# Two thirds of a recurrent layer's norm and projections moved into the expert stage ahead of it

## The edit

While the expert stage of layer 0 works on its last two tiles (from slot 80 of the last but one), it also normalises the first four tiles (256 context and 256 latent tokens) for layer 1, transposes them, and makes the ten recurrent and ten gate projections for them. Their weight blocks are loaded there, and once more in the recurrent stage, which does the same for the two remaining tiles alone. The choices for the last tile are made at twice the rate before. The room is that of the query weights, shared by both stages. The projections take PSUM from the experts' output, which has one buffer instead of two; its reading moves from slot 6 to slot 1 of the next tile in both expert stages. Scale and shift of the norm are applied by ScalarE in the transposed copy, from columns loaded once.

```diff
+class Early:                                  # the room shared by both stages
+    def load(self, sp, io, mod_dram, sem):
+        for s in range(2):
+            sp.dma_start(self.scol[:, s, :], mod_dram[s, 1, 1].rearrange("(c p) -> p c", p=P), allow_slow_non_contiguous=True).then_inc(sem, 16)
+            sp.dma_start(self.bcol[:, s, :], mod_dram[s, 1, 0].rearrange("(c p) -> p c", p=P), allow_slow_non_contiguous=True).then_inc(sem, 16)
+        sp.dma_start(self.gcol[:], io["norm1_gT"]).then_inc(sem, 16)
+    def shift(self, nc, act, out, src, s, c):
+        return nc.scalar.activation(
+            out, src, ACT.Identity, bias=self.bcol[:, s, c : c + 1], scale=self.scol[:, s, c : c + 1])
...
 peer_stage:
-        psY = m.ps("psY", [P, 2, NTILE, PART])
+        psY = m.ps("psY", [P, NTILE, PART])
+            psA = m.ps("psA", [P, 2, 512])
...
+            if early is not None and j == M - 2:
+                return [((j + 1, i), at) for i, at in ((2 * hd - 1, 0), (2 * hd, 6)) if 0 <= i < HEADS]
...
+        NORM_AT, BLOCK_AT = 80, 94            # slots from the start of tile M - 2
+        def early_block(s):
+            s -= BLOCK_AT
+            if 0 <= s < DC * RB:
+                return s // DC, s % DC, 1
+            s -= DC * RB
+            if 0 <= s < DC // 2 * RB:
+                return RB + s // (DC // 2), s % (DC // 2) * 2, 2
+            return None
...
 SyncE:
+                    early.load(sp, io, mod_dram, ecol_in)
...
+                    for n in range(2 * RB):
+                        if n >= 2:
+                            sp.wait_ge(eblock, n - 1)
+                        src = io["rg_w_inT"][n + RB if n < RB else n - RB].rearrange("p (k n) -> p k n", k=DC)
+                        sp.dma_start(EW[:, n % 2, :, :], src).then_inc(ew_in[n % 2], 16)
 ScalarE, between the slots:
+                def early_act(s):              # Square, Sqrt, 4 x 8 shift, and per block:
...
+                        if s == early_ends(n) + 2:
+                            act.wait_ge(eblock, n + 1)
...
+                                nc.scalar.copy(early.raw[:, n, RAW_CTX : RAW_CTX + CTX], psA[:, n % 2, 0:CTX])
+                                nc.scalar.copy(
+                                    early.raw[:, n, RAW_LAT : RAW_LAT + ELAT], psA[:, n % 2, CTX : CTX + ELAT]
+                                ).then_inc(etaken, 1)
...
 VectorE:
-                            if hd == 0 and k == 6 and j >= 1:
+                            if hd == 0 and k == 1 and j >= 1:
                                 add_tile(j - 1)
+                            if early is not None:
+                                early_dve(g - E0)
 TensorE, after the matmuls of a slot:
-                            if hd == 0 and k == 0 and j >= 2:
-                                pe.wait_ge(y_taken, j - 1)
+                            if hd == 0 and k == 0 and j >= 1:
+                                pe.wait_ge(y_taken, j)
...
+                        for c in range(k0, k0 + steps):
+                            ins = nc.tensor.matmul(
+                                psA[:, n % 2, 0 : a1 - a0], EW[:, n % 2, c, :], early.hT[:, c, a0:a1],
+                                start=(c == 0), stop=(c == DC - 1),
+                            )
...
 mixer_rg_stage (LATE = 256 tokens):
-                norm.tensor(nc, pe)
...
+                    for k in range(DC):
+                        ins = nc.tensor.matmul(
+                            psG[:, n % 2, 0:LATE], W[:, n % RING, k, :], hT[:, k, :], start=(k == 0), stop=(k == DC - 1)
+                        )
...
-                norm.scalar_sums(nc, act, lambda e, t: None)
-                norm.scalar_out(nc, act)
...
-                    t, h = n // 2, n % 2
+                    h, t = n // LT, n % LT     # outputs: first half of the columns, then the second
```

More of the change, by code:

```diff
@@ L674, in _, with __init__, scale, peer_stage @@
                     ins.then_inc(y_ready, 1)
-def peer_stage(nc, io, mod_dram, X, ident, fold, eps, layer, T0, out):
+ETILES = 4
+ELAT = ETILES * P - CTX
+class Early:
+    NLOADS = 5
+    def __init__(self, m):
+        self.space = m.sb("space", [P, 2 * KEYS * HEADS * (DC + 1)])
+        n = 0
+        self.hT = self.space[:, n : n + DC * ETILES * P].rearrange("p (c t) -> p c t", c=DC)
+        n += DC * ETILES * P
+        self.xs = self.space[:, n : n + D].rearrange("p (b d) -> p b d", b=1)
+        n += D
+        self.raw = self.space[:, n : n + RB * RAWW].rearrange("p (b t) -> p b t", b=RB)
+        n += RB * RAWW
+        self.G = self.space[:, n : n + RB * SEQ].rearrange("p (b t) -> p b t", b=RB)
+        self.scol, self.bcol, self.gcol = m.sb("scol", [P, 2, DC]), m.sb("bcol", [P, 2, DC]), m.sb("gcol", [P, DC])
+    def load(self, sp, io, mod_dram, sem):
[3 more added lines that the diff above has]
+        sp.dma_start(self.gcol[:], io["norm1_gT"]).then_inc(sem, 16)
+    def scale(self, nc, st):
+        for s in range(2):
+            st.did(
+                nc.vector.scalar_tensor_tensor(
+                    out=self.scol[:, s, :], in0=self.scol[:, s, :], scalar=1.0, in1=self.gcol[:], op0=ALU.add, op1=ALU.mult
+                )
+            )
+        st.settle()
+    def shift(self, nc, act, out, src, s, c):
+        return nc.scalar.activation(
+            out, src, ACT.Identity, bias=self.bcol[:, s, c : c + 1], scale=self.scol[:, s, c : c + 1]
+        )
+def peer_stage(nc, io, mod_dram, X, ident, fold, eps, layer, T0, out, early=None):
     M = NT - T0
@@ L701, in peer_stage @@
         m = Pool(nc, ctx, f"peer{layer}")
-        wq = m.sb("wq", [P, DC, 2 * HEADS * KEYS])
-        keys = m.sb("keys", [P, 2 * HEADS, KEYS])
+        if early is None:
+            wq = m.sb("wq", [P, DC, 2 * HEADS * KEYS])
+            keys = m.sb("keys", [P, 2 * HEADS, KEYS])
+        else:
+            wq = early.space[:, 0 : 2 * KEYS * HEADS * DC].rearrange("p (c n) -> p c n", c=DC)
+            keys = early.space[:, 2 * KEYS * HEADS * DC :].rearrange("p (s n) -> p s n", n=KEYS)
+            EW = m.sb("EW", [P, 2, DC, P])
+            ess = m.sb("ess", [P, 2 * ETILES])
+            psA = m.ps("psA", [P, 2, 512])
+            ew_in = [m.sem(f"ew_in{r}") for r in range(2)]
+            ecol_in, esq_done, estd_ready, exs_ready, etr_ready, ehT_ready, epad, eblock, etaken = (
+                m.sem(x)
+                for x in (
+                    "ecol_in", "esq_done", "estd_ready", "exs_ready", "etr_ready", "ehT_ready", "epad", "eblock", "etaken",
+                )
+            )
         A, B, g2 = m.sb("A", [P, D]), m.sb("B", [P, D]), m.sb("g2", [P, D])
@@ L862, in exp_half @@
                     nc.scalar.activation(four, four, ACT.Exp).then_inc(exp_done, 1)
+                def early_act(s):
+                    if NORM_AT - 12 <= s < NORM_AT - 12 + 2 * ETILES and s % 2 == 0:
+                        t = (s - NORM_AT + 12) // 2
+                        if t == 0:
+                            act.wait_ge(x_done, 2 * ETILES)
+                            act.wait_ge(q_ready, NWORK)
+                            act.wait_ge(s_ready, NWORK)
+                        act.wait_ge(esq_done, t)
+                        nc.scalar.activation(
+                            early.xs[:, 0, :], X[:, t, :], ACT.Square, accum_out=ess[:, t : t + 1]
+                        ).then_inc(esq_done, 1)
+                    if s == NORM_AT - 12 + 2 * ETILES:
+                        act.wait_ge(esq_done, ETILES)
+                        nc.scalar.activation(
+                            ess[:, ETILES:], ess[:, 0:ETILES], ACT.Sqrt, bias=eps[:, 0:1], scale=1.0 / D
+                        ).then_inc(estd_ready, 1)
+                    if NORM_AT + 2 <= s < NORM_AT + 2 + 3 * ETILES and (s - NORM_AT - 2) % 3 == 0:
+                        t = (s - NORM_AT - 2) // 3
+                        act.wait_ge(etr_ready, t + 1)
+                        for c in range(DC):
+                            ins = early.shift(
+                                nc, act, early.hT[:, c, t * P : (t + 1) * P], psT[:, c * P : (c + 1) * P], stream(t), c
+                            )
+                        ins.then_inc(ehT_ready, 1)
+                    for n in range(2 * RB):
+                        if s == early_ends(n) + 2:
+                            act.wait_ge(eblock, n + 1)
+                            if n < RB:
+                                act.wait_ge(epad, 1)
+                                nc.scalar.copy(early.raw[:, n, RAW_CTX : RAW_CTX + CTX], psA[:, n % 2, 0:CTX])
+                                nc.scalar.copy(
+                                    early.raw[:, n, RAW_LAT : RAW_LAT + ELAT], psA[:, n % 2, CTX : CTX + ELAT]
+                                ).then_inc(etaken, 1)
+                            else:
+                                nc.scalar.activation(
+                                    early.G[:, n - RB, 0:ELAT], psA[:, n % 2, 0:ELAT], ACT.Gelu_apprx_tanh
+                                ).then_inc(etaken, 1)
```

(162 more changed lines are left out.)

16 lines of the change are left out of this document (12 added, 4 removed).

## The computation

```python
for layer in range(2):
    sh1, sc1, g1, sh2, sc2, g2 = split(silu(c) @ mod_w[layer] + mod_b[layer])    # the same for ctx from c_ctx
    h, hc = modulate(rmsnorm(x, norm1_g), sh1, sc1), modulate(rmsnorm(ctx, norm1_g), sh1c, sc1c)
    y, yc = mixer_ab(...) if layer == 0 else mixer_rglru(h, hc, ...)
    x = x + g1 * y;  x = x + g2 * peer_ffn(modulate(rmsnorm(x, norm2_g), sh2, sc2))
    if layer == 0: ...                                     # the same for ctx
return rmsnorm(x, final_norm_g)

def mixer_rglru(h, hc):                    # 512 latent tokens, 256 context tokens, D = 1024
    gate, xr = split(h @ w_in)             # 1280 columns each; of hc only xr is used
    xr, xr_c = dwconv(xr), dwconv(xr_c)    # 4 taps
    for d in range(2):                     # forward and backward
        a, u = rglru_coeffs(...)           # two 128x128 gate products per block, sigmoid, exp, sqrt
        ...                                # scan over the context, then over the latent tokens
    return (gelu(gate) * (lat[0] + lat[1])) @ w_out

def peer_ffn(h):                           # per token 8 heads choose 16 of 16384 experts
    ue, ve = u_tab[eidx], v_tab[eidx]      # 128 rows of each, gathered from HBM
    return (gelu(h . ue) * gate) @ ve
```

## Baseline

| what | us |
|---|---|
| median of 3 runs | 4284.09 (4284.03 to 4287.06) |
| the profiled execution, its span | 4286.18, 4284.4 |
| busy: PE, VectorE (DVE), ScalarE (ACT), GpSimd (POOL) | 2830.9, 2595.0, 1203.2, 1586.5 |
| gathers (software queue) | 1342.26 MB, 76.0% of the DMA engines' span |

### Its profile

One profiled execution on the slowest core, in us unless ns is written; L12 is line 12 of the kernel. 1 busy time (PEld: TensorE's weight loads), 2 busy tenths in 40 slices (PEclk: granted clock), 3 DMA queues, 4 the chain that ended last, 5 costly groups with the idle time before them and its releaser, 6 DMA issues. The chain is left out here.

```text
span 4284.4 us, 44825 instructions
## 1 busy us (share of the span) xinstructions
PE 2830.9 (66%) x15696; PEld 1166.3 (27%) x15696; DVE 2595.0 (61%) x5783; ACT 1203.2 (28%) x3851; POOL 1586.5 (37%) x1324
## 2 busy tenths in 40 slices
PE   3698957766666666666655559866767666665554
PEld 0355533322222222222211125423333222222111
DVE  1227258876676676676664452554887666666444
ACT  0112133332222222222322232441333222222222
POOL 0000034444444444444444420331444444444443
PEclk8799978878877878888887779988888888788777
DMA  9510099999999999999999971115999999999998
GB/s 401 227 40 1 1 366 414 418 409 419 418 414 416 418 409 419 418 412 419 419 410 420 420 287 44 35 54 231 417 419 411 416 419 416 414 419 417 410 420 346
DMA packets 206482, 1465.34 MB, mean 342 GB/s; under 512 B 23632, under 2 KB 25936, under 8 KB 38704
## 3 DMA queue, kind: packets, MB, share of 16 engines
q0 software_dynamic: 184320, 1342.26, 76.0%
q1 hardware_dynamic: 21936, 120.22, 7.1%
HBM read 1460.19 MB, written 2.20 MB: 341 GB/s over the span
## 5 line engine op out<-in xcount | busy, mean ns | idle before, releaser
L1121 PE MATMUL peer_psY<-peer_UV,peer_diag 64*64 64x512 f32 x10240 | 1704.2, 795 | 1175.9 <-ACT peer_diag L851 1174.0
L794 POOL DMA_INDIRECT peer_UV<-in_peer_uv,peer_experts x1280 | 1502.0, 1173 | 2398.7 <-PE peer_psY L1121 1602.9
L1026 DVE CUSTOM_DVE_ANT_0 peer_UV<-peer_UV,peer_h 128x1024 f32<-128x1024 f32 x1280 | 1565.1, 1224 | 1006.6 <-DMA peer_UV<-in_peer_uv,peer_experts 1003.3
L1121 PEld LDWEIGHTS peer_psY<-peer_UV,peer_diag 64*64 64x64 f32 x10240 | 401.8, 163 | 2320.5 <-ACT peer_diag L851 1869.4
L833 ACT ACTIVATE peer_act_out<-peer_dots 128x2 f32<-128x2 f32 x640 | 130.4, 204 | 2095.9 <-DVE peer_dots L1026 2095.8
L851 ACT ACTIVATE peer_diag<-all_fold,peer_wgt 128x64 f32<-128x64 f32 x1280 | 375.4, 340 | 20.9
L1079 PEld LDWEIGHTS peer_psq<-peer_hT,peer_wq 128*128 128x128 f32 x2560 | 322.8, 209 | 114.5 <-issue 93.3
L1079 PE MATMUL peer_psq<-peer_hT,peer_wq 128*128 128x128 f32 x2560 | 338.0, 295 | 18.4 <-DMA peer_wq<-in_peer_wq 15.9
L841 ACT ACTIVATE peer_wgt<-peer_act_out,peer_gate 128x1 f32<-128x1 f32 x1280 | 307.0, 286 | 21.5 <-ACT peer_act_out L833 0.3
L1237 PE MATMUL rg_psG<-rg_hT,rg_late 128*128 128x512 f32 (+1 forms) x480 | 178.9, 530 | 2.5 <-PE rg_psG L1237 1.3
L1351 POOL TENSOR_TENSOR rg_big<-rg_big,rg_XC 128x772 f32<-128x772 f32 x20 | 40.6, 2032 | 223.4 <-ACT rg_big L1327 223.4
(11 more groups left out here) (186 smaller groups left out, 2254.3 us busy)
## 6 DMA issues: line engine op xcount, KB each, us to landing
mod_W<-in_mod_wT SPq DMA_DIRECT2D x24, 2048.0 KB, 23.3
peer_UV<-in_peer_uv,peer_experts POOLq DMA_INDIRECT x1280, 11.1
peer_wq<-in_peer_wq SPq DMA_DIRECT2D x2, 7168.0 KB, 27.6
rg_late<-in_rg_w_inT SPq DMA_DIRECT2D x20, 512.0 KB, 3.5
ab_WA<-in_ab_w_in SPq DMA_DIRECT2D x1, 4096.0 KB, 17.7
ab_WB<-in_ab_w_in SPq DMA_DIRECT2D x1, 4096.0 KB, 27.3
ab_WA<-in_ab_w_out SPq DMA_DIRECT2D x1, 4096.0 KB
rg_wg<-in_rg_gatesT SPq DMA_DIRECT2D x1, 2560.0 KB, 14.4
```

Source lines behind the costliest of these rows:

```text
L794: pool.indirect_dma_start(UV[:, g % RING, :], None, uv_tab, bass.IndirectOffsetOnAxis(ap=experts[:, j % 2, s : s + 1], axis=0)).then_inc(u ...
L1026: nc.vector.tensor_tensor_reduce(UV[:, r, 0:D], UV[:, r, 0:D], h[:, j % 2, :], 1.0, 0.0, ALU.mult, ALU.add, dots[:, g % DOTS : g % DOTS + ...
L1121: ins = nc.tensor.matmul(psY[held, j % 2, i, :], diag[rows, g % DIAGS, :], UV[rows, g % RING, D + PART * c : D + PART * c + PART], start=( ...
```

## On the chip

The edit saved 2.2% of the run time.

| what | before | after |
|---|---|---|
| median | 4285.58 us (4 runs, 4284.03 to 4288.34) | 4191.72 us (4 runs, 4187.73 to 4194.36) |
| ratio, 95% interval | | 0.978 (0.9763 to 0.9796) |
| span of the profiled execution | 4284.4 us | 4192.6 us |
| PE busy over the span | 2830.9 us | 2818.2 us |

A forecast was written before the change was run, and what follows sets the result against it. The prediction took gathers (DMA) to bound the expert stage and PE the recurrent stage. Its terms, -120 + 25 + 8 + 10 + 5 = -72, gave 4212 us, range 4170 to 4250 us.

The forecast's parts named there:

- The saving in the recurrent stage: Recurrent stage: about 120 of 394 us saved, as the remaining chain with the outputs takes an estimated 260 to 290 us.
- The 104 us of PE: Recurrent stage: three fifths of its projected columns go, leaving 75 of 178.9 us of PE projections.
- The head: Start of the recurrent stage: 15 us less, as norms of four of six tiles and the load of their rows go.
- That PE would then no longer set the pace: Recurrent stage after the change: turns of sigmoid, exp, product and scan set the pace, estimated at 260 to 290 us with outputs.
- The cost of the weight bytes: Gathers' stage: twenty more weight blocks of 512 KB, 10.5 MB at 416 GB/s, cost 25 us, as DMA has no free time.
- 23 us of further costs: Added beside the weight bytes: 8 us for column loads, 10 for the close fit on PE, 5 for tile boundaries.
- Close fit: Gathers' stage: moved PE work, 0.9 us per 2.5 us slot beside the experts' 1.3, fits but closely; 10 us allowed.
- Column loads: Loads of the norm's scale and shift columns, in 4-byte pieces, may cost 8 us.
- Boundaries: Single output buffer: PE waits about 2 us at each of eight tile boundaries; gathers hide most, 5 us remain.
- The way to slower: Last two tiles: in-order PE and ScalarE streams delay the gather ring's release, about 4336 us; chance of slower 0.04.

## Review

### Why the prediction was right, and where it missed

**The main cause.** The kernel is 94 us faster (4285.6 to 4191.7) because projections on PE left a stage that PE bound and went into one that the gathers bind. With the old number of columns projected again in the recurrent stage, and everything else as after the change, the kernel took 4281.6 us: 90 of the 94 us were gone. The recurrent stage was then still 24.7 us shorter than before, 17.0 of them up to its first convolution (the norm of four tiles had moved too), but the expert stage ahead of it still ended 22.3 us later, and the two nearly cancelled.

**The saving in the recurrent stage** was forecast as about 120 us of 394, and was 115.9 of 402.4; the stage before began at 2531.7 us, not at about 2540. The 104 us of PE were sized right (178.9 fell to 76.3, so 102.6), and by the run with the old columns put back, 91.1 us of the stage went with them. The head was put at 15 us less. Up to the first convolution the stage is 22.7 us shorter, but part of that is the first block's projection: with the old columns put back 17.0 were left. The rest of the saving shows as 60.9 us up to the first scan, where PE had been busy 111 of 114 us, and 32.1 us from there to the last product with the gate.

**That PE would then no longer set the pace** held behind the first scan only. With seven of eight projection matmuls left out of the recurrent stage, which took 60 us of PE away, the kernel took 4174.8 us, only 16.9 less, and the stage itself was 14.9 shorter. Up to the first scan this step missed: PE was still busy 49.64 of 53 us after the change, and that stretch gave 12 of the 14.9 us. VectorE comes next there (busy 37.16 of 41 us).

**The cost of the weight bytes** was forecast as 25 us for 10.5 MB at 416 GB/s. The first expert stage ended 23.5 us later. With 18 of the 20 blocks not loaded there, and every matmul kept, the kernel took 4168.4 us, 23.4 less, and the last tile's gathers took 319 us again instead of 339 (320 before). The DMA share was 1.01 in all three, so the bytes added there are paid for. The Trainium skill, DMA: Bandwidth & Descriptors, section "Issuing engines are not separate DMA queues", says that transfers started by ScalarE, SyncE or GpSimd run on the same sixteen DMA engines and interleave; the trace agrees, with a block of 512 KB landing in 7.9 us beside the gathers and in 3.5 us in the recurrent stage.

**The step that failed: 23 us of further costs.** The forecast added 8 us for the loads of the norm's scale and shift columns, 10 because the moved matmuls fit only closely beside the experts' own on PE, and 5 because PE waits at each tile boundary for the single output buffer. Together with the bytes that was 48 us, and about 24 were measured (23.5 and 0.5 in the two expert stages).
- Close fit: with seven of eight early matmuls left out and the loads kept, the kernel took 4189.7 us, 2.0 less, within the spread of the runs, so this term was at most about 2. The moved matmuls took 143.2 us of PE, not the 104 forecast, and still fit. The forecast laid them on top of the experts' 1.3 us a slot as it was before. In the last tile the granted clock rose from a mean of 0.77 to 0.90, and the experts' own matmuls became shorter, from 836 to 709 ns; PE was busy 256.90 of 339 us. Whether the fit would have cost anything at the lower clock, no run shows.
- Column loads: they go out between 553.8 and 577.9 us, most of them ahead of the first gather, which came no later than before (at 575.8 us against 576.1). From it to the 129th gather, the first tile took 318.5 us before and 320.6 after, so they cost at most 2.1.
- Boundaries: PE did wait longer than the 2 us forecast. The waits after the change (who waited for whom: us in total, times, longest) show it at all eight:

```profile
PE peer_psY L1299 <- DVEq L1131: 36.5, 8, 5.9
```

That is 4.6 us each. Still the second expert stage, which has three of them and nothing else of the change, took 1350.8 us against 1350.3, so the gathers in flight cover them there. The other five can't be told apart within the first stage, but the weight bytes alone account for its 23.5 us (23.4 came back without 18 of the 20 blocks).

With a saving 4 us too large and costs 24 us too large, two errors that partly cancel, the sum came out as 4212, about 20 us above the measured time, inside its range of 4170 to 4250.

**The way to slower**, PE's and ScalarE's streams holding up the gather ring, did not come: the last tile with all the early matmuls but without their loads took 319 us, as before the change.

### What to carry to other kernels

Work moved from a stage bound by one engine into one bound by DMA was free here up to its bytes, as the engine had room there: price the bytes at the stage's own rate, and look for work that brings few. Don't add a safety term for every new wait when a ring of transfers in flight stands between that wait and the bound; here waits of 4.6 us left no mark. Once the old bound is gone, taking more from it pays little (60 us of PE gave 16.9), so look for the next one in the stretch where the time now stands.

### What the runs showed of the hardware

The moved matmuls paid for part of themselves. In the last tile before the change PE was busy 179 of 320 us at a mean granted clock of 0.77, between the two levels of 1.2 and 2.4 GHz, and the experts' matmuls took 836 ns each. After it PE was busy 257 of 339 us at 0.90, and the same matmuls took 709 ns. The lines are those of the last tile's gathers before, after, and after with seven of eight of the moved matmuls left out:

```profile
L1121 PE MATMUL peer_psY<-peer_UV,peer_diag 64*64 64x512 f32 x1020 | 179.4, 836 | 141.6 <-ACT peer_diag L851 141.6
```

```profile
L1299 PE MATMUL peer_psY<-peer_UV,peer_diag 64*64 64x512 f32 x1020 | 158.1, 709 | 82.1 <-ACT peer_diag L938 79.5 <-DVEq L1131 2.6
```

```profile
L1301 PE MATMUL peer_psY<-peer_UV,peer_diag 64*64 64x512 f32 x1020 | 180.1, 839 | 143.2 <-ACT peer_diag L938 139.2 <-DVEq L1131 4.0
```

Without them the clock is back at 0.78 and the matmuls at 839 ns, so the work itself raised the clock; 179.4 - 158.1 = 21.3 us of PE came back in one tile. The Trainium skill, TensorE: Matmul & The Clock Gate, Part 1, puts it as "the default state is throttled, and activity releases the throttle"; the trace agrees, with 0.77, 0.90 and 0.78 for the three.
